# Expert weights in 4 MB and 2 MB pieces, add-back in three bf16 parts

## The edit

Gate/up weights are loaded with two transfers a block. Partition p of one holds rows 4p to 4p+3 of a half of the matrix (512 rows), 32 KB in one run; it fills four slots, and is issued when all four have been used. The first three blocks keep 1 MB pieces. The down weights come in two transfers of 2 MB, 16 KB a partition. The columns of the transposed activations are taken with a stride of 4, to match. The add-back multiplies by a plain 0/1 matrix in bf16; the result is scaled by each row's gate and split into three bf16 parts, which are accumulated. The last block keeps a float32 add-back. The end is rearranged: shares are turned earlier, and ScalarE and GpSimd take a part of the final scaling.

```diff
+        hidT_last = projf[:, 11904:12416].rearrange("p (c t) -> p c t", c=4)
+        share_last = projf[:, 13504:13504 + T]
+        x_wtd = statesf[0:TP, 0:1024].rearrange("p (i d) -> p i d", i=2)
...
-        share = projf[:, 12832:12832 + T]
-        hotg = projf[0:TP, 13120:13120 + NI * 128].rearrange("p (i s) -> p i s", i=NI)
+        hots = projf[0:TP, 13120:13312].bitcast(BF16).rearrange("p (i s) -> p i s", i=NI)
+        share = projf[:, 13312:13456].bitcast(BF16)
+        ident_bf = projf[0:TP, 13456:13456 + TP // 2].bitcast(BF16)
+        y_parts = [a.bitcast(BF16) for a in (projf[:, 12832:13088], statesf[:, 2048:2304], statesf[:, 2304:2560])]
...
+            def gu_rows(e, q):
+                src = w_gu[0, e, 512 * q:512 * q + 512, :] if isinstance(e, int) else \
+                    w_gu[0][bass.ds(e, 1), 512 * q:512 * q + 512, :].rearrange("a p n -> (a p) n")
+                return src.rearrange("(p a) n -> p a n", a=4)
+
             def gu_load(e, k):
-                src = w_gu[0, e, 128 * k:128 * k + 128, :] if isinstance(e, int) else \
-                    w_gu[0][bass.ds(e, 1), 128 * k:128 * k + 128, :].rearrange("a p n -> (a p) n")
-                sp.dma_start(ring[:, k, :], src).then_inc(w_arrived[k], 16)
-
-            def down_load(e, k):
-                src = w_down[0, e, 256 * k:256 * k + 256, :] if isinstance(e, int) else \
-                    w_down[0][bass.ds(e, 1), 256 * k:256 * k + 256, :].rearrange("a p n -> (a p) n")
-                sp.dma_start(ring[:, KT + k, :].rearrange("p (j n) -> p j n", j=2),
-                             src.rearrange("(p j) n -> p j n", p=128)).then_inc(w_arrived[KT + k], 16)
+                sp.dma_start(ring[:, k, :], gu_rows(e, k // 4)[:, k % 4]).then_inc(w_arrived[k], 16)
+
+            def gu_load4(e, q):
+                sp.dma_start(ring[:, 4 * q:4 * q + 4, :], gu_rows(e, q)).then_inc(w_arrived[4 * q], 16)
+
+            def down_load(e, q):
+                src = w_down[0, e, 512 * q:512 * q + 512, :] if isinstance(e, int) else \
+                    w_down[0][bass.ds(e, 1), 512 * q:512 * q + 512, :].rearrange("a p n -> (a p) n")
+                sp.dma_start(ring[:, KT + 2 * q:KT + 2 * q + 2, :].rearrange("p s (j n) -> p s j n", j=2),
+                             src.rearrange("(p s j) n -> p s j n", p=128, s=2)).then_inc(w_arrived[KT + 2 * q], 16)
 
             def gu_loads(b, e):
-                for k in range(KT):
-                    sp.wait_ge(sg["gu_used"], GU0 + 8 * b - 8 + k + 1)
-                    gu_load(e, k)
+                for q in range(KT // 4):
+                    sp.wait_ge(sg["gu_used"], GU0 + 8 * b - 8 + 4 * q + 4)
+                    gu_load4(e, q)
 
             def down_loads(b, e):
-                for k in range(4):
-                    sp.wait_ge(sg["down_used"], DOWN0 + 4 * b - 4 + k + 1)
-                    down_load(e, k)
-
-            for k in range(4):
-                sp.sem_inc(w_arrived[KT + k], 16)
+                for q in range(2):
+                    sp.wait_ge(sg["down_used"], DOWN0 + 4 * b - 4 + 2 * q + 2)
+                    down_load(e, q)
...
-                sp.dma_start(extra[k], w_gu[0, 1, 128 * k:128 * k + 128, :]).then_inc(sg[f"wx_in{k}"], 16)
+                sp.dma_start(extra[k], gu_rows(1, k // 4)[:, k % 4]).then_inc(sg[f"wx_in{k}"], 16)
...
+            for i in range(1, NI):
+                pool.wait_ge(sg["comb_taken"], 6 * nb + COMB0 + 2 * i - 4)
+                pool.sem_inc(sg["wait_passed"], 1)
+                L.tell(gp.tensor_tensor(x_wtd[:, i - 1, :], x_tok[:, i, 512:D], nfin_b[:, 512:D], ALU.mult), "f_weighted", i)
...
-                    last = tr(turned[:, c, :], xg[:, 128 * c:128 * c + 128], ident[:])
+                    last = tr(turned[:, c, :], xg[:, c::4], ident[:])
...
             def turn_share(b):
-                pe.wait_ge(sg["hotg_built"], AHEAD + b + 1)
+                pe.wait_ge(sg["hots_built"], AHEAD + b + 1)
                 for i in range(NI):
-                    last = tr(bank(7)[:, TP * i:TP * i + TP], hotg[:, i, :], ident[0:TP, 0:TP])
+                    mm(bank(7)[:, TP * i:TP * i + TP], hots[:, i, :], ident_bf, start=True, stop=True)
+                for i in range(NI):
+                    last = mm(bank(7)[:, T:T + 3], hots[:, i, :], gate_b[:, i, :], start=i == 0, stop=i == NI - 1)
                 last.then_inc(sg["share_turned"], 1)
 
-            def combine(taken, i, banks=(5, 6)):
+            def combine(taken, i):
+                pe.wait_ge(sg["comb_taken"], taken + 2 * i)
+                for q in range(3):
+                    for j in range(2):
+                        last = mm(bank(5 + j)[0:TP, :], share[64 * j:64 * j + 64, TP * i:TP * i + TP],
+                                  y_parts[q][64 * j:64 * j + 64, :], start=q == 0, stop=q == 2)
+                last.then_inc(sg["comb_done"], 1)
+
+            def combine_last(taken, i):
                 if taken is not None:
-                    pe.wait_ge(sg["comb_taken"], taken + 2 * i)
+                    pe.wait_ge(sg["comb_taken"], taken)
                 for j in range(2):
-                    last = mm(bank(banks[j])[0:TP, :], share[64 * j:64 * j + 64, TP * i:TP * i + TP],
+                    last = mm(bank(LAST_BANKS[i][j])[0:TP, :], share_last[64 * j:64 * j + 64, TP * i:TP * i + TP],
                               y_out[64 * j:64 * j + 64, :], start=True, stop=True)
                 last.then_inc(sg["comb_done"], 1)
 
@@ -990,10 +1027,10 @@
                 pe.wait_ge(sg["hid_ready"], AHEAD + b + 1)
                 pe.sem_inc(sg["wait_passed"], 1)
                 for c in range(4):
-                    last = tr(hid_T[:, c, :], hid[:, 256 * (c // 2) + c % 2:256 * (c // 2) + 256:2], ident[:])
+                    last = tr(hid_T[:, c, :], hid[:, c::4], ident[:])
                 last.then_inc(sg["hid_turned"], 1)
 
-            def gate_up(b, turn=False, share_of=None, next_rows=True, from_extra=False, add_of=None):
+            def gate_up(b, turn=False, share_of=None, next_rows=True, from_extra=False, add_of=None, paired=False):
                 pe.wait_ge(sg["xg_ready"], b + 1)
                 pe.wait_ge(sg["sel_gu_ready"], b + 1)
                 pe.wait_ge(sg["up_clipped"], b + 1)
@@ -1006,6 +1043,8 @@
                     if from_extra and k < len(extra):
                         w = extra[k]
                         pe.wait_ge(sg[f"wx_in{k}"], 16)
+                    elif paired:
+                        pe.wait_ge(w_arrived[k], 16 * (b + 1) if k % 4 == 0 else 48)
                     else:
                         pe.wait_ge(w_arrived[k], 16 * (b + 1))
                     for j in range(4):
@@ -1018,31 +1057,34 @@
                         turn_hid(b - 1)
                     if next_rows and k == 5:
                         pick_rows(b + 1)
-                    if add_of is not None and k in (2, 4, 6):
-                        if k == 2:
-                            pe.wait_ge(sg["share_ready"], AHEAD + add_of + 2)
-                            pe.wait_ge(sg["y_ready"], AHEAD + add_of + 2)
-                        combine(6 * add_of + COMB0, k // 2 - 1)
-
-            def down(b, add_at=(0, 2, 4), banks=((5, 6),) * NI):
+                    if add_of is not None and k >= 5:
+                        if k == 5:
+                            pe.wait_ge(sg["y_split"], AHEAD + add_of + 1)
+                        combine(6 * add_of + COMB0, k - 5)
...
+            def down(b, add_at=(0, 2, 4), turns=False, h=hidT):
                 pe.wait_ge(sg["sel_dn_ready"], AHEAD + b + 1)
                 pe.wait_ge(sg["y_ready"], AHEAD + b + 1)
                 for j in range(2):
                     mm(bank(4)[64 * j:64 * j + 64, :], sel_dn, b3[:, 2048 + 512 * j:2560 + 512 * j], start=True, stop=False)
                 pe.wait_ge(sg["hidT_ready"], AHEAD + b + 1)
                 for k in range(KT):
-                    if k % 2 == 0:
+                    if k % 4 == 0:
                         pe.wait_ge(w_arrived[KT + k // 2], 16 * b + 32)
                     for j in range(2):
                         n = (k % 2) * 1024 + 512 * j
-                        last = mm(bank(4)[64 * j:64 * j + 64, :], hidT[:, k % 4, 64 * (k // 4):64 * (k // 4) + 64],
+                        last = mm(bank(4)[64 * j:64 * j + 64, :], h[:, k % 4, 64 * (k // 4):64 * (k // 4) + 64],
                                   ring[:, KT + k // 2, n:n + 512], start=False, stop=k == KT - 1)
                     if k % 2:
                         last.then_inc(sg["down_used"], 1)
                     if k in add_at:
-                        if k == 0:
-                            pe.wait_ge(sg["share_ready"], AHEAD + b + 1)
-                        combine(6 * b + COMB0 - 6, add_at.index(k), banks[add_at.index(k)])
+                        if k == add_at[0]:
+                            pe.wait_ge(sg["y_split"], AHEAD + b)
+                        combine(6 * b + COMB0 - 6, add_at.index(k))
```

(154 more changed lines are left out.)

31 lines of the change are left out of this document (14 added, 17 removed).

## What the kernel has to compute

```python
gu = xb @ w_gu[e] + b_gu[e]              # 1024 -> 2048, float32
gate, up = gu[:, :D_FF], gu[:, D_FF:]
gate = jnp.minimum(gate, SWIGLU_LIMIT)
up = jnp.clip(up, -SWIGLU_LIMIT, SWIGLU_LIMIT)
hmid = (up + 1.0) * gate * jax.nn.sigmoid(SWIGLU_ALPHA * gate)
y_e = hmid @ w_down[e] + b_down[e]       # 1024 -> 1024
y = y.at[row_tok].add(y_rows * row_gate[:, None])
...
y_out = _rmsnorm(x + y, norm_final)
```

## Where the time went without the edit

| what | before |
|---|---|
| median of 3 runs | 1305.01 us (1304.98 to 1307.53) |
| the profiled execution: its own time / its span | 1306.43 us / 1304.7 us |
| TensorE busy | 1258.8 us, 96% |
| VectorE / ScalarE / GpSimd busy | 474.7 / 199.9 / 65.2 us |
| read from HBM | 443.88 MB |
| gate/up transfers | 253 of 1024 KB, median 24.3 us from issue to landing |
| down transfers | 128 of 1024 KB, median 23.4 us from issue to landing |

### Profiler output for the unedited kernel

One profiled execution on the slowest core, in us unless ns is written; L12 is line 12 of the kernel. 1 busy time (PEld: TensorE's weight loads), 2 busy tenths in 40 slices (PEclk: granted clock), 3 DMA queues, 4 the chain that ended last, 5 costly groups with the idle time before them and its releaser, 6 DMA issues.

```text
span 1304.7 us, 19058 instructions
## 1 busy us (share of the span) xinstructions
PE 1258.8 (96%) x7105; PEld 544.9 (42%) x7105; DVE 474.7 (36%) x990; ACT 199.9 (15%) x347; POOL 65.2 (5%) x146
## 2 busy tenths in 40 slices
PE   7999989989899999999999999999999999999996
PEld 5887857655433333333333333333333333333321
DVE  1184776354553332222333222223333222222244
ACT  3223512222510000000000000000000000000002
POOL 3002102001300000000000000000000000000000
PEclk9999999999999999999999999999999999999998
DMA  9343307419689999999999999999999999999994
GB/s 302 130 154 131 115 6 245 161 52 361 257 340 404 422 422 422 422 422 422 422 422 422 422 421 422 422 422 422 422 422 422 422 422 422 422 422 422 422 422 186
DMA packets 87684, 450.56 MB, mean 345 GB/s; under 512 B 11746, under 2 KB 21080, under 8 KB 38392
## 3 DMA queue, kind: packets, MB, share of 16 engines
q1 hardware_dynamic: 82580, 446.18, 84.4%
q10 hardware_dynamic: 5068, 3.89, 1.2%
HBM read 443.88 MB, written 6.26 MB: 345 GB/s over the span
## 4 chain that ended last, share of the span: by engine, by line
PE 49%; DMA 16%; SPq 4%; DVE 1%; issue 0%; ACT 0%
PE ps L1012 22%; DMA ring<-in_w_gu 14%; PE ps L1038 14%; PE ps L985 6%; SPq L371 4%; PE ps L964 3%; DMA ring<-in_w_down 2%; PE ps L972 1%; PE ps L993 1%; PE ps L1002 1%; PE ps L1031 1%; PE ps L978 1%; DVE x_tok L1827 0%; DVE x_tok L1769 0%; SPq L381 0%
## 5 line engine op out<-in xcount | busy, mean ns | idle before, releaser
L1012 PE MATMUL ps<-ring,proj 128*64 128x512 f32 x2024 | 466.5, 598 | 6.9 <-DMA ring<-in_w_gu 6.3
L1038 PE MATMUL ps<-ring,proj 128*64 128x512 f32 x1024 | 245.7, 602 | 2.0 <-DMA ring<-in_w_down 1.6
L1012 PEld LDWEIGHTS ps<-ring,proj 128*64 128x64 f32 x2024 | 137.1, 137 | 254.4 <-issue 201.5
L1744 DVE TENSOR_SCALAR proj<-ps 128x512 f32<-128x512 f32 x32 | 22.1, 691 | 400.4 <-PE ps L1012 399.4
L1769 DVE TENSOR_TENSOR x_tok<-x_tok,ps 96x512 f32<-96x512 f32 x192 | 122.5, 678 | 98.6 <-PE ps L985 98.6
L1038 PEld LDWEIGHTS ps<-ring,proj 128*64 128x64 f32 x1024 | 64.9, 136 | 153.1 <-issue 146.5
L985 PE MATMUL ps<-proj 64*96 64x512 f32 x384 | 105.3, 627 | 0.6 <-DVE proj L1758 0.6
L615 PE MATMUL ps<-feat,ring 128*128 128x280 f32 x384 | 97.0, 404 | 0.0
L583 PE MATMUL ps<-feat,ring 128*128 128x280 f32 x384 | 93.2, 406 | 0.2 <-DVEq L1352 0.2
L583 PEld LDWEIGHTS ps<-feat,ring 128*128 128x128 f32 x384 | 74.0, 194 | 18.9 <-DVE feat L1351 0.5
L615 PEld LDWEIGHTS ps<-feat,ring 128*128 128x128 f32 x384 | 71.3, 191 | 19.5 <-issue 3.3
(11 more groups left out here) (361 smaller groups left out, 856.5 us busy)
## 6 DMA issues: line engine op xcount, KB each, us to landing
ring<-in_w_gu SPq DMA_DIRECT2D x253, 1024.0 KB, 24.3
ring<-in_w_down SPq DMA_DIRECT2D x128, 1024.0 KB, 23.4
ring<-in_w_in SPq DMA_DIRECT2D x11, 2048.0 KB, 9.1
ring<-in_w_in SPq DMA_DIRECT2D x2, 1024.0 KB, 9.1
out<-states SPq DMA_DIRECT2D x1, 2048.0 KB, 8.7
ring<-in_w_oa SPq DMA_DIRECT2D x1, 2048.0 KB, 7.7
ring<-in_w_ob SPq DMA_DIRECT2D x1, 2048.0 KB, 10.6
ring<-in_w_out SPq DMA_DIRECT2D x1, 2048.0 KB, 7.9
```

Source lines behind the costliest of these rows:

```text
L1012: last = mm(bank(j // 2)[64 * (j % 2):64 * (j % 2) + 64, :], xgT[:, k % 4, k // 4, :], w[:, 512 * j:512 * j + 512], start=False, stop=k == ...
L1038: last = mm(bank(4)[64 * j:64 * j + 64, :], hidT[:, k % 4, 64 * (k // 4):64 * (k // 4) + 64], ring[:, KT + k // 2, n:n + 512], start=False ...
L1744: ts(hid_g, bank(0), SWIGLU_LIMIT, None, ALU.min).then_inc(sg["gate_clipped"], 1)
```

## Measured

Change in run time: -0.39%.

The changed kernel takes 1300.8 us (median of 6 runs, 1299.94 to 1302.3) against 1305.95 us for the kernel before on the same chip. The ratio is 0.9961, 95% interval 0.9949 to 0.9973: 0.4% faster, clear of noise, but 9 us short of the forecast. The profiled execution's span is 1298.3 us (its own time 1300.08 us) against 1304.7 us.

The account below looks back on a forecast made before the run. The prediction took the weight transfers to set the end, TensorE close behind. It summed 1305 - 16 (longer pieces) + 5 (coarse waits) - 2.5 (rearranged end) = 1291.5 us, and predicted 1292 us, range 1283 to 1306.

Parts of the forecast that it names:

- The kernel is bound by the weight stream: Whole kernel: DMA engines fully busy from 466 us at 422 GB/s, 29.8 us a block; TensorE close behind.
- Each run costs 8.5 ns: Expert weight transfers: fixed 8.5 ns a piece plus 27.1 bytes per ns; longer pieces save about 16 us over some 29 blocks.
- the line: Weight stream: piece time fitted from 2 KB and 8 KB pieces, giving 431 GB/s for 32 KB and 428 for 16 KB.
- The coarse pieces: Weight waits: 4 us more at the end, 1 us in the first blocks, no queue starving in the steady state.
- The bf16 add-back: TensorE's three add-backs a block: bf16 instead of float32 takes off 1.2 us a block, mostly off the path.
- The rearranged end: End of kernel: earlier turn of the last share and shared final scaling give back about 2.5 us.

## Afterwards

### Why the prediction was right about the stream and wrong about the sum

The main cause of the outcome: runs of 32 KB and 16 KB raise the weight stream from 422 to 431 GB/s, worth 16 to 18 us, while the large transfers that carry them cost about 12 us, because TensorE can start on a piece only when all of it has landed, and the next is asked for only when all of it is used. Both were measured singly. With transfers as large as in the change (4 MB and 2 MB) but runs of 8 KB the kernel took 1317.49 us, at 422 GB/s; with long runs, 1300.8 us at 431 GB/s. With transfers of 1 MB in runs of 8 KB, at the same 422 GB/s and with the rest of the change kept, it took 1305.85 us. The rest of the change, the bf16 add-back and the rearranged end, came to about nothing.

- **The kernel is bound by the weight stream, TensorE close behind.** Right. With only the loading changed and the heavier float32 add-back kept, the kernel took 1300.21 us, as fast as with all of the change.
- **Each run costs 8.5 ns beside 27.1 bytes per ns, so the rate rises to 431 GB/s and 16 us are saved.** Right. The rate was 431 GB/s; between the kernel with 8 KB runs and the changed one, with equal transfers, the last gate/up starts 17.8 us apart (1.0 us of it was there at the first block already), the medians differ by 16.7 us, and the ratios, which allow for the chip, by 15.9 us. Against the kernel before the gain shows late: that kernel was paced by TensorE until about 860 us, so the changed one was only 1.2 us ahead at block 18, and 8.9 us at block 31, the last. With 16 KB runs throughout the rate was 428 GB/s, as the line gives it. The Trainium skill, "DMA: Bandwidth & Descriptors", section "Where 436 GB/s comes from", puts the ceiling of the port side at 435 GB/s. The trace agrees as far as it goes: the largest mean seen here is 431 GB/s, and the line through the two rates of the kernel before (about 390 and 422 GB/s), an estimate, tends to 434 GB/s for very long runs. The 390 was read off uneven slices, so the 8.5 ns is a rough figure that came out well.
- **The coarse pieces cost 5 us: 4 at the end, 1 in the first blocks, and nothing in the steady state, as no queue starves there.** This is the step that failed, by putting the steady state at nothing. The whole price measured is 12.3 us (span 1316.7 us with large transfers against 1304.4 us with 1 MB, both in 8 KB runs at 422 GB/s; 11.6 us by the medians), in three parts.
  - At the end it is 2.9 us in that pair, so the end was sized about right; asking for the last down weights in 1 MB pieces took 4.3 us off the changed kernel, 3.4 of it at the end.
  - In the first blocks the stream fell 3.1 us behind (286.27 MB for 287.56 by 900 us, and as far behind by 600 us). Of this 0.8 us is not the pieces', as the traced execution reached the first gate/up that much later (twelve matmuls just ahead of it took 2.25 us for 1.49); the rest, 2.3 us for the 1 forecast, goes with later requests (the first 4 MB piece was asked for at 409.74 us, where the kernel with 1 MB pieces asks for the first of its four at 403.17).
  - The remaining 6.4 us are what I had put at nothing: the finish of the stream isn't the finish of TensorE. With 1 MB pieces TensorE's last wait in a gate/up is for the sixth of eight; with 4 MB pieces it can't start on the fifth slot before the eighth has landed. Two more pieces of 1 MB at 422 GB/s are 5.0 us, and the fifth slot's matmuls 1.9 us: an estimate of 6.9 us for the 6.4 measured. This is paid once, when TensorE meets the stream, and then carried along: the two kernels' gate/up starts are 1.2 us apart at block 7, 9.4 us at block 13 and 9.5 us at the last. So the changed kernel shows only 22 waits of at most 0.9 us in the steady part. With 2 MB gate/up pieces the stream ran at 428 GB/s, 3 GB/s slower, and the kernel took 1301.03 us, no slower in total, which fits.
- **The bf16 add-back takes 1.2 us of TensorE a block, mostly off the path.** Off the path, right; the size was twice too large. Where TensorE doesn't wait for weights, a block took 28.85 us before (gate/up starts at 429.73 and 458.58 us) and 28.24 us after (428.87 and 457.11 us), 0.61 us less. I had taken each float32 group's whole length, 1.10 us, though the next matmul starts 1.03 us after it, and had priced the bf16 matmuls by the row pick, one group of eighteen. In three groups the next matmul starts 0.78 us after each (822.80 to 823.58 us in the trace after), and the transposes of the picked rows, now with stride 4, got longer, 0.75 us for 0.66.
- **The rearranged end gives back 2.5 us.** Wrong. With all transfers at 1 MB and the rest of the change kept, the ratio to before is 0.9996. In that kernel the stretch from the last gate/up to the last add-back took 41.1 us for 41.5: the earlier turn of the last share gave at most 0.4 us, and TensorE waited longer for ScalarE's copy of the hidden values (1.17 us for 0.44) and for VectorE before the last add-back (1.38 us for 0.63). From the last add-back to the end the changed kernel took longer, 13.54 us for 12.95; with the scaling on VectorE alone it is 12.91 us. GpSimd's products (1288.57 to 1289.84 us and 1290.10 to 1291.57 us) overlap VectorE's scaling of the first tile (from 1289.70 us), and VectorE's pair takes 2.42 us for 1.53. The Trainium skill, "SBUF — State Buffer", section "SBUF: two separate sides", says that GpSimd and a VectorE operation with two inputs in SBUF take turns on one pair of ports, each holding it for a whole instruction. The trace agrees in the growth: VectorE's pair is 0.89 us longer where GpSimd's products overlap it, and back at 1.53 us without them. Whether the two took turns or shared the ports it does not show.

In sum: -16 forecast and -16 to -18 measured for the long runs, +5 forecast and +12 measured for the large pieces, -2.5 forecast and about 0 measured for the rest. That gives 1291.5 us forecast; the measured terms give 1300 to 1302 us, and the kernel took 1300.8 us.

### What to carry to other kernels

Where a queue of loads is never empty, look at the bytes of one contiguous run, not at those of a transfer. Here the run set the rate (422 GB/s with 8 KB, 431 with 32 and 16 KB), and the transfer set how far the engine trails the stream. So lay out long runs, and keep small the pieces that the engine waits for and the last requests of a kernel; here 1 MB pieces for the last 4 MB alone took off another 4.3 us, nearly as much as the whole change. No run here has long runs and 1 MB pieces throughout, so whether both can be had at once is open. A lead that the transfers have gained is time only when the engine's last instruction moves too: compare the starts of the last big matmuls, not the rates.

### What the runs showed that I had not expected

- A transfer of 4 MB in runs of 8 KB streamed at exactly the rate of four transfers of 1 MB, 422 GB/s. The Trainium skill, "DMA: Bandwidth & Descriptors", section "Measured (HBM→SBUF, 128 partitions, SWDGE, issued from GpSimd)", gives 78% of peak for one transfer of 1 MB and 97% for 16 MB; queued one behind another on the sync engine's queue, as here, 1 MB transfers ran at 97% of 435 GB/s.
- Taking 0.61 us of work a block from TensorE raised its idle time from 2.6 to 23.1 us over 759 us and moved the end by nothing (1300.21 and 1300.8 us).
